# Attention with the exponentials as stationary operand and V with a ones column moving, local key tiles only for queries in reach, prompt and latent heads in turn

## The edit

Per head there are now two units, prompt (both sequences) and latent, in turn. The exponential tile (keys by queries) is the stationary operand in pieces of 128 queries; V of the head, stored with a column of ones behind its 128 channels, is the moving one, so that a query tile's output and its denominator come out in 129 columns with queries on the partitions. Banks that hold two such outputs are cleared first by a matmul with zeros. VectorE takes reciprocals of the denominator columns and scales each query tile; TensorE turns the result back with matmuls against the identity, and VectorE copies it out. Local key tile j meets only the query tiles of `LOCAL_Q[j]` (18 of 24 pairs), in scores, bias and exponential alike; the second half of the grid is held in reversed order of its tiles so that one program fits both. A latent unit takes its cached keys first. Weighted matmuls run two steps behind the scores instead of one. A bias table has 2304 columns instead of 3072. The host's change of `_bias_table` and the order of the outputs is left out here.

```diff
--- before.py
+++ after.py
@@ -21,6 +21,9 @@
 NEG = -30000.0
 NSLOT = 3
 KB = 1024
+LOCAL_Q = [(0, 3), (0, 4), (0, 4), (0, 4), (2, 4), (3, 4)]
+NBIAS = sum(b - a for a, b in LOCAL_Q) * 128
+VW = 130
 SB_BYTES = 207 * KB
 
 
@@ -82,7 +85,7 @@
     b_adaT_d = din("b_adaT", [128, 6, 16])
     nvT_d = din("nvT", [128, 4, 16])
     w_in = din("w_in", [D, DIN])
-    biasT_d = din("biasT", [NH, 128, 6, 512])
+    biasT_d = din("biasT", [NH, 128, 1, NBIAS])
     lnv_d = din("ln_v", [1, 1024])
     wsT_d = din("w_sT", [128, 8, 128])
     bs_d = din("b_s", [1, 1024])
@@ -169,17 +172,18 @@
         kb16 = bf(70 * KB, 2048).rearrange("p (t f) -> p t f", f=512)
         hT = bf(76 * KB, 16 * 1024).rearrange("p (k t) -> p k t", t=1024)
         hTH = bf(108 * KB, 16 * 256).rearrange("p (k t) -> p k t", t=256)
-        pt = [bf(108 * KB + i * KB, 512) for i in range(3)]
-        rc = [f32(112 * KB + i * 2 * KB, 512) for i in range(2)]
+        pt = [bf(108 * KB + i * KB, 512) for i in range(4)]
+        on = [bf(112 * KB + i * KB, 512) for i in range(2)]
+        rc = [f32(114 * KB + i * 16, 4) for i in range(2)]
         kcT = bf(116 * KB, NH * 512).rearrange("p (h t) -> p h t", t=512)
-        VC = bf(124 * KB, 4096).rearrange("p (t f) -> p t f", f=1024)
+        zeros = bf(203 * KB + 256, 258)
+        VC = bf(195 * KB, 4 * NH * VW).rearrange("p (t h d) -> p t h d", h=NH, d=VW)
         xg = [f32((132 + i * 32) * KB, 4 * D).rearrange("p (t d) -> p t d", d=D) for i in range(2)]
         qT = bf(132 * KB, NH * 1024).rearrange("p (h t) -> p h t", t=1024)
         kTP = bf(148 * KB, NH * 512).rearrange("p (h t) -> p h t", t=512)
-        VP = bf(156 * KB, 4 * 1024).rearrange("p (t f) -> p t f", f=1024)
-        kTS = bf(164 * KB, NH * 768).rearrange("p (h t) -> p h t", t=768)
-        VS = bf(176 * KB, 6 * 1024).rearrange("p (t f) -> p t f", f=1024)
-        stg = [f32(188 * KB + i * 2 * KB, 512) for i in range(3)]
+        kTS = bf(156 * KB, NH * 768).rearrange("p (h t) -> p h t", t=768)
+        VX = bf(168 * KB, 10 * NH * VW).rearrange("p (t h d) -> p t h d", h=NH, d=VW)
+        stg = [f32(188 * KB + 512 + i * 2 * KB, 512) for i in range(3)]
         GV = bf(188 * KB, 8 * 1024).rearrange("p (t f) -> p t f", f=1024)
         rtile = f32(204 * KB, 512)
         guT = bf(148 * KB, 8 * 1024).rearrange("p (c t) -> p c t", t=1024)
@@ -233,7 +237,7 @@
         QKV_ADA[2560].append(next(later))
         slab_ada(*QKV_ADA[2560][1])
         def slab_bias(h):
-            slab(("bias", h), (biasT_d[h], 0, 6, 512))
+            slab(("bias", h), (biasT_d[h], 0, 1, NBIAS))
 
         for h in range(2):
             slab_bias(h)
@@ -296,7 +300,7 @@
             if key == ("win", 0):
                 put(key, 116, "win0")
             elif key[0] == "bias":
-                at = (66, 194)[key[1] % 2]
+                at = (124, 66)[key[1] % 2]
                 put(key, at, f"bias{key[1] % 2}", at)
             elif key[0] in ("wpa", "wpb"):
                 put(key, 196, "wp", "wp")
@@ -342,16 +346,29 @@
         rs2 = stat_cols(8)
 
 
-        UNITS = []
-        for s_ in range(2):
-            for h in range(NH):
-                kts = [(kTP[:, h, s_ * 256 + kt * 128:s_ * 256 + (kt + 1) * 128],
-                        VP[:, s_ * 2 + kt, h * 128:(h + 1) * 128], None) for kt in range(2)]
-                UNITS.append((h, s_ * 256, 256, kts))
+        UNITS, STEPS = [], []
         for h in range(NH):
-            kts = [(kTS[:, h, j * 128:(j + 1) * 128], VS[:, j, h * 128:(h + 1) * 128], j) for j in range(6)]
-            kts += [(kcT[:, h, j * 128:(j + 1) * 128], VC[:, j, h * 128:(h + 1) * 128], None) for j in range(4)]
-            UNITS.append((h, 512, 512, kts))
+            for kind in range(2):
+                u = len(UNITS)
+                UNITS.append((h, kind * 512))
+                if kind == 0:
+                    for s_ in range(2):
+                        STEPS.append((u, "prompt", s_, 2 * s_, 2))
+                else:
+                    for j in range(4):
+                        STEPS.append((u, "cached", j, 0, 4))
+                    for j, (lo, hi) in enumerate(LOCAL_Q):
+                        STEPS.append((u, "local", j, lo, hi - lo))
+        LAST_STEP = {st[0]: n for n, st in enumerate(STEPS)}
+        FIRST_STEP = {}
+        for n, st in enumerate(STEPS):
+            FIRST_STEP.setdefault(st[0], n)
+        CLOSES = {}
+        for n, (u, kind, j, lo, nq) in enumerate(STEPS):
+            for qt in ((2 * j, 2 * j + 1) if kind == "prompt" else range(lo, lo + nq)):
+                CLOSES[(u, qt // 2)] = (n, qt)
+        WIDTH = [512 if st[1] == "prompt" else 128 * st[4] for st in STEPS]
+        BIAS_AT = [128 * sum(hi - lo for lo, hi in LOCAL_Q[:j]) for j in range(6)]
 
         FFN = [(0, 0, 0), (0, 1, 0), (0, 0, 1), (0, 1, 1)]
         FFN += [(cbp, j, tb) for cbp in range(1, 22) for j in range(2) for tb in range(2)]
@@ -468,6 +485,9 @@
                     pool.wait_ge("pe", "slab", k)
                 if key == ("bias", 0):
 
+                    pool.wait_ge("pe", "slab", ("win", 0))
+                if key == ("bias", 1):
+
                     pool.wait_ge("pe", "k", 7, 0)
                 if key == ("wpa", 0):
 
@@ -493,7 +513,14 @@
                 if key == QKV_ADA_KEY:
 
                     pool.wait_ge("pe", "slab", ("win", 0))
-                    G.dma_start(out=VC, in_=cv_d.rearrange("(t p) f -> p t f", p=128)).then_inc(*tick("vc", "in", n=16))
+                    for t in range(4):
+                        G.dma_start(out=VC[:, t, :, 0:128], in_=cv_d[t * 128:(t + 1) * 128, :].rearrange("p (h d) -> p h d", d=128)).then_inc(
+                            *tick("vc", "in", t, n=16))
+                    mark("vc", "in")
+                    pool.wait_ge("pe", "xT", 2, 7)
+                    G.memset(zeros, 0.0)
+                    G.memset(VC[:, :, :, 128:129], 1.0)
+                    G.memset(VX[:, :, :, 128:129], 1.0).then_inc(*tick("pool", "ones"))
                 if key == ("win", 4096):
                     G.dma_start(out=wsT, in_=wsT_d).then_inc(*tick("ws", "in", n=16))
 
@@ -687,35 +714,63 @@
 
             pe.wait_ge("act", "v", 1, 9)
             pe.wait_ge("vc", "in")
-            nth = [0]
-
-            def pv(u, i, n_, q, va, last):
-                pe.wait_ge("act", "exp", n_)
-                if i == 0:
-                    bank(3 + u % 2, "dve", "oa", u)
-                    bank(5 + u % 2, "dve", "rc", u)
-                T.matmul(banks[3 + u % 2][:, 0:q], lhsT=va, rhs=pt[n_ % 3][:, 0:q], start=(i == 0), stop=last)
-                T.matmul(banks[5 + u % 2][:, 0:q], lhsT=onesb, rhs=pt[n_ % 3][:, 0:q], start=(i == 0), stop=last).then_inc(
-                    *tick("pe", "pv", n_))
-
-            for u, (h, q0, q, kts) in enumerate(UNITS):
-                if q0 == 512:
+            pe.wait_ge("pool", "ones")
+
+            def scores(n):
+                u, kind, j, lo, nq = STEPS[n]
+                h, q0 = UNITS[u]
+                ps = bank(n % 3, "act", "exp", n)
+                if kind == "prompt":
+                    for kt in range(2):
+                        mm = T.matmul(ps[:, kt * 256:(kt + 1) * 256], lhsT=kTP[:, h, j * 256 + kt * 128:j * 256 + (kt + 1) * 128],
+                                      rhs=qT[:, h, j * 256:(j + 1) * 256], start=True, stop=True)
+                elif kind == "cached":
+                    mm = T.matmul(ps[:, 0:512], lhsT=kcT[:, h, j * 128:(j + 1) * 128], rhs=qT[:, h, 512:1024], start=True, stop=True)
+                else:
+                    w = nq * 128
                     bias, = slab_in_use(("bias", h))
-                behind = None
-                for i, (ka, va, ba) in enumerate(kts):
-                    n_ = nth[0]
-                    nth[0] += 1
-                    ps = bank(n_ % 3, "act", "exp", n_)
-                    mm = T.matmul(ps[:, 0:q], lhsT=ka, rhs=qT[:, h, q0:q0 + q], start=True, stop=(ba is None))
-                    if ba is not None:
-                        mm = T.matmul(ps[:, 0:q], lhsT=identb, rhs=bias[:, ba, :], start=False, stop=True)
-                    mm.then_inc(*tick("pe", "S", n_))
-                    if behind:
-                        pv(*behind)
-                    behind = (u, i, n_, q, va, i == len(kts) - 1)
-                pv(*behind)
-                if q0 == 512:
+                    T.matmul(ps[:, 0:w], lhsT=kTS[:, h, j * 128:(j + 1) * 128], rhs=qT[:, h, 512 + lo * 128:512 + (lo + nq) * 128],
+                             start=True, stop=False)
+                    mm = T.matmul(ps[:, 0:w], lhsT=identb, rhs=bias[:, 0, BIAS_AT[j]:BIAS_AT[j] + w], start=False, stop=True)
+                mm.then_inc(*tick("pe", "S", n))
+                if n == LAST_STEP[u] and kind == "local":
                     slab_done(("bias", h))
+
+            def weighted(n):
+                u, kind, j, lo, nq = STEPS[n]
+                h, q0 = UNITS[u]
+                pe.wait_ge("act", "exp", n)
```

(107 more changed lines are left out.)

## The program it belongs to

```
# context queries (16 sequences of 256): softmax over their own 256 keys, no position
s = einsum('bqhd,bkhd->bhqk', q, k) * ATTN_SCALE;  o = softmax(s) @ v
# latent queries (4 grids of 16 rows x 64 columns): window of 8 rows x 16 columns with a
# learned bias per head, and all 512 cached keys, in one softmax
for r in rows:
    rs  = clip(r - 4, 0, 8)                                   # keys of grid rows rs .. rs+7
    s_w = q_r @ k[rs:rs+8] * ATTN_SCALE + bias[h, dr, dc];  -inf outside the 16 columns
    s_c = q_r @ k_ctx * ATTN_SCALE
    p   = softmax(concat([s_w, s_c]))
    o_r = p_w @ v[rs:rs+8] + p_c @ v_ctx
```

## Where the time went without the edit

| | us |
|---|---|
| median of 3 runs | 2075.77 (2052.14 to 2076.45) |
| profiled execution | 2054.74, span 2053.7 |
| attention, first score matmul to last weighted one | 386.7 to 503.8 |
| of it the 16 prompt units | 386.7 to 422.2 |
| last ring slab ahead of the later bias tables (`w_ada`), issued | 384.58 |
| bias table of head 2, issued | 433.81 |
| next ring slab (`w_in`), issued | 503.99 |

### Profiler output for the unedited kernel

The page is one execution under the profiler, slowest core; times in us unless marked ns, Lnnn a source line. Parts: engine busy times, 40 slices in busy tenths (PEclk is TensorE's granted clock), DMA queues, the critical chain, the costliest instruction groups (busy, mean ns, idle before and its releaser), DMA issues.

```text
span 2053.7 us, 22342 instructions; the slowest of 8 cores (2042.6 to 2053.7 us)
## 1 busy us (share of the span) xinstructions
PE 1874.0 (91%) x9124; PEld 875.2 (43%) x9124; DVE 453.3 (22%) x748; ACT 339.4 (17%) x683; POOL 137.8 (7%) x141
## 2 busy tenths in 40 slices
PE   0536999788998999999999999999999999999997
PEld 0413554332444444444455444444444444444443
DVE  0421221454244122121465101010100100011023
ACT  1300211254321100111145100000000000011010
POOL 1000000000000000000001000000000000000000
PEclk9867999789999999999999999999999999999999
DMA  9999579964799788888676877777877773665757
GB/s 229 155 155 179 85 124 152 160 96 67 94 137 139 103 128 125 128 122 134 123 197 135 99 75 73 74 76 75 81 82 78 67 85 47 91 95 77 121 105 262
DMA packets 230996, 237.76 MB, mean 116 GB/s; under 512 B 3632, under 2 KB 218736, under 8 KB 226288
## 3 DMA queue, kind: packets, MB, share of 16 engines
q0 software_dynamic: 219248, 182.72, 69.5%
q1 hardware_dynamic: 10496, 45.22, 7.2%
q10 hardware_dynamic: 1152, 8.39, 1.0%
HBM read 398.03 MB, written 21.00 MB: 204 GB/s over the span
## 4 chain that ended last, share of the span: by engine, by line
PE 81%; DMA 11%; DVE 3%; issue 2%; another core or an unknown queue 2%; ACT 1%; DVEq 0%; SPq 0%; POOL 0%; ACTq 0%; POOLq 0%
PE bank L555 58%; PE bank L838 11%; DMA big<-w_ada 6%; PE bank L556 4%; DMA big<-w_in 2%; DVE big L1189 1%; PE bank L697 1%; PE bank L609 1%; DMA big<-x1s 1%; PE bank L536 1%; PE bank L548 1%; PE bank L709 1%; PE bank L698 1%; DMA big<-w_o 1%
## 5 line engine op out<-in xcount | busy, mean ns | idle before, releaser
L555 PE MATMUL bank<-big 128*128 128x512 bf16 x5818 | 1319.4, 378 | 16.6 <-DVE big L1299 4.9
L555 PEld LDWEIGHTS bank<-big 128*128 128x128 bf16 x5818 | 569.7, 98 | 694.4 <-issue 34.6
L838 PE MATMUL bank<-big 128*128 128x512 bf16 x1408 | 304.2, 379 | 2.3 <-DVE big L1338 1.3
L838 PEld LDWEIGHTS bank<-big 128*128 128x128 bf16 x1408 | 137.6, 98 | 168.9 <-issue 3.3
L1338 DVE TENSOR_TENSOR big<-bank,big 128x512 bf16<-128x512 f32 x88 | 60.8, 691 | 544.8 <-PE bank L556 538.6
L556 PE MATMUL bank<-big 128*128 128x512 bf16 x422 | 159.1, 377 | 0.0
L1026 ACT ACTIVATE big<-bank 128x512 f32<-128x512 f32 x88 | 52.5, 597 | 546.2 <-PE bank L556 546.2
L536 PE MATMUL bank<-big 128*32 128x512 bf16 x384 | 31.1, 453 | 101.1 <-DMA big<-w_ada 101.1
L1050 DVE COPY big<-bank 128x512 f32<-128x512 f32 x24 | 16.6, 690 | 326.2 <-PE bank L536 326.2
L981 ACT ACTIVATE big<-bank 128x512 bf16<-128x512 f32 x64 | 38.2, 597 | 287.6 <-PE bank L556 287.6
L1350 DVE TENSOR_TENSOR big<-bank,big 128x512 f32<-128x512 f32 x32 | 22.1, 690 | 240.1 <-ACT big L1033 230.6
(11 more groups left out here) (128 smaller groups left out, 803.0 us busy)
## 6 DMA issues: line engine op xcount, KB each, us to landing
big<-w_ada POOLq DMA_DIRECT2D x24, 2048.0 KB, 23.4
big<-w_in POOLq DMA_DIRECT2D x18, 2048.0 KB, 32.1
big<-w_gate POOLq DMA_DIRECT2D x22, 1024.0 KB, 17.1
big<-w_up POOLq DMA_DIRECT2D x22, 1024.0 KB, 21.7
big<-w_down POOLq DMA_DIRECT2D x14, 1408.0 KB, 14.1
big<-xin SPq DMA_DIRECT2D x2, 4096.0 KB, 31.0
big<-xin SPq DMA_DIRECT2D x8, 1024.0 KB, 5.1
x1s<-big ACTq DMA_DIRECT2D x8, 1024.0 KB, 4.6
```

Source lines behind the costliest of these rows:

```text
L555: T.matmul(ps, lhsT=lhs(k), rhs=rhs(k), start=(k == 0), stop=False)
L838: mm = T.matmul(ps[:, :], lhsT=actT[t // 4][:, k0 + k, (t % 4) * 128:(t % 4 + 1) * 128], rhs=w[:, k, :], start=(kk == 0 and k == 0), stop= ...
```

## Measured

The kernel now needs 1.0% less time.

The kernel after the change takes 2040.7 us (median of 20 runs, lowest 2026.11) against 2058.6 us before (20 runs, lowest 2049.42). The ratio is 0.990, 95% interval 0.987 to 0.993: about 21 us faster. Every ratio in this document is to the kernel before and leaves out the executions in which some cores ran at a lower granted clock, which the medians hold. The profiled execution took 2040.16 us.

The account below looks back on a forecast made before the run. VectorE's reciprocals (35 us) and TensorE's latent matmuls (81.6 us) were taken to bound attention. A gain of 61 us, less about 23 us of stall, ends attention 36 us earlier: 2019, stated as 2022 us, range 2002 to 2046.

Parts of the forecast that it names:

- What bounds the old kernel: Attention: VectorE's 1.75 us reciprocal and multiply hold prompt units (35 us); TensorE's wide matmuls hold latent units (81.6 us).
- The price of a small matmul: Attention heads on TensorE: added small matmuls follow one another at about 55 ns, 50 per head, 2.7 us.
- the rival: Attention: each small matmul occupies TensorE for 0.22 us, 14.6 us a head, kernel 2065 us; chance of slower 0.04.
- 7 us a head: Attention: TensorE 6.3 us, ScalarE 6.4 us, with gaps 7 us per head; 56 us instead of 117.
- The stall on the head-2 table: Attention: bias 2, wanted near 405 us, queues behind a weight slab, lands near 428; about 23 us new stall.
- 424 less 2.5 plus 4: Landing of bias 2: DMA saturated to about 424 us, smaller tables give back 2.5, bias 2 takes 4; near 428.
- It is lost time, and what follows only shifts: After attention: the next weight slab's ring slot is freed at the same point, so later work only shifts; 2019 us.
- The order of units costs something: Attention: latent heads begin early, so bias 2 is wanted near 405 us; before, prompt units gave it until 440.
- Low clock: Attention, around the stall for bias 2: the stall may keep the 0.50 clock for some more us.
- 36 us forecast: End of attention: after stall, remaining heads and tail, it ends near 468 us, 36 us earlier.

## Review

### Why the prediction was right in direction and range, and too high in the gain

The main cause of the outcome: without waits for tables attention shrank from 115 us to about 73, and a new wait of 24 to 30 us for one DMA, the bias table of head 2, with the low clock behind it, took back 28 of these 42 us. With tables of two heads used by all and nothing loaded for the others, the wait was gone, attention took 72.8 us, and the kernel 0.976 of the time before instead of 0.990.

- *What bounds the old kernel.* Said: prompt units by VectorE's 1.75 us reciprocal, latent units by TensorE's wide matmuls. Right: the new reciprocals take 0.16 us each, the wide matmuls are fewer, and attention is shorter.
- *The price of a small matmul.* Said: 55 ns, weight load hidden, with 0.22 us each as the way to a slower kernel. It was 55 ns in groups of four; the rival did not occur.
- *7 us a head.* Missed: a head took 8.5 us. The sum of the engines' work was right (with one wait removed a head took 6.9 us), but it left out the chain across engines: on VectorE the copy of the latent unit before (0.69 us), two reciprocals (0.23 us together) and four scalings (1.13 us together) come before TensorE may turn a prompt unit back. TensorE waited 1.3 us for it in six of the eight heads, 9.2 us in all with a last wait at the end of attention. Asking for that output four steps later, on top of a better slab order, took 5.3 us off attention and 12 us off the kernel by the ratio.
- *The stall on the head-2 table.* The mechanism was right: latent units begin earlier, the table stands behind weight slabs in a saturated queue. Said: wanted at 405 us, landed at 428, 23 us. Measured on the slowest core: TensorE stopped near 413 and resumed at 443, 30 us; the median core waited 27 us. Both ends were mis-sized, and the errors partly cancel, which is luck. Counted from the start of attention, the table was to be wanted after 18 us and to land after 41; in the median of the cores it was wanted after 23 and landed after 50. It was wanted later because the first two heads took 11 and 8.5 us on the slowest core, not 7. It landed later because the sum took 424 us, where it put the end of saturation, for the end of the slab: in the kernel before the mean share was still 1.01 from 424 to 426 us, 0.61 to 428 and 0.14 to 430, and the slab had landed only at 430.4. (The terms as written, 424 less 2.5 plus 4, also give 425.5 and not 428.) In the changed kernel's slowest core the slab was issued 3 us later and landed near 440, the table 3 us after it; why the slab took 7 us longer there is open (2 us in the median of the cores). The Trainium skill, "DMA: Bandwidth & Descriptors", section "Why a DMA increments its semaphore by 16 and not by 1", says that the engines of one transfer finish independently and that only the full count means that all has landed. The trace agrees: the mean share of the 16 engines was 0.35 between 435 and 440 us and 0.12 from there to 443, and TensorE still waited until 443.
- *It is lost time, and what follows only shifts.* Right. With the same bytes queued in another order (tables of heads 2 and 3 ahead of one weight slab, those of heads 4 to 7 ahead of the next) the ratio was 0.981, and no wait of that size came up behind attention.
- *The order of units costs something.* Said only as part of the stall. It lost 12 us: with all prompt units first the changed kernel ran at 0.984 instead of 0.990, with a wait of 10 us for the table in the median of the cores instead of 27. The kernel before with its units in turn ran at 1.014, 28 us slower than before, half of it by the same wait for a table (11 to 16 us) and most of the rest by waits for VectorE (22 instead of 10 us).
- *Low clock.* Said: the stall may keep the clock at 0.50 for some us more. It did: TensorE worked from 443 to 448 us at 0.50, was granted 0.83 from 448 to 450 and 1.00 after that, so an estimated 2 to 3 us were lost.

The sum in hindsight: 36 us forecast, less about 4 for the longer stall, 9 to 12 for the heads' wait for VectorE and 2 to 3 for the low clock, is 17 to 21. Measured were 21 by the ratio, of which the traces place 18: 14.7 in attention and 3.4 in a wait behind it that is gone. The measured median of 2040.7 us lies 19 us above the forecast of 2022, within the range of 2002 to 2046 but near its slow end.

What stays open: why the kernel's gain by the two edits is not what attention shortens (17 us in the ratio for 22 in attention with the tables ahead, 12 for 5.3 with the later turning back). Each interval is 4 to 6 us wide on either side, which may cover it; in the second pair of profiled executions the median core gains what attention does, 5.4 us.

### What to carry to other kernels

When a stage is reordered or made faster, list what each later step needs from the transfer queue, and when: a load that used to land unseen under another stage becomes a stall of its own, and small urgent loads belong ahead of big ones that are wanted later. Read the landing of a transfer from its own issue and time to landing, not from the point where the mean DMA share falls. And when the work of a step is summed engine by engine, add the chain that crosses engines: a result asked for a few steps later cost nothing here, and asked for too early it stopped the engine that sets the pace.

### What the runs showed of the hardware

- Pairs of a 128x128 weight load and a 129-column matmul follow one another at 55 ns at the full clock, although a weight load alone is shown with 95 to 98 ns: the loads overlap the matmuls and one another's shown time.
- After 30 us without a matmul TensorE began at the granted clock 0.50 (1.2 GHz) and was at 1.00 (2.4 GHz) in the window from 450 to 455 us; without the stall, with two tables for all heads, it was at 1.00 from 400 to 430 us. DMA load did not hold it back: the DMA share was 0.86 in that window.
- On the slowest core a transfer of 576 KB took 5.2 to 5.8 us in an empty queue and 42 us behind two 2 MB slabs, of which the last 8 us passed with the DMA engines more than half idle on average (shares of 0.51, 0.25 and 0.12 from 435 to 437, to 440 and to 443 us).
